# The stores of the activation parts move from SyncE to ScalarE

**Profiler page.** One profiled execution on the slowest core, in us unless ns is written; L12 is line 12 of the kernel. 1 busy time (PEld: TensorE's weight loads), 2 busy tenths in 40 slices (PEclk: granted clock), 3 DMA queues, 4 the chain that ended last, 5 costly groups with the idle time before them and its releaser, 6 DMA issues.

```text
span 2362.7 us, 34413 instructions
## 1 busy us (share of the span) xinstructions
PE 2253.2 (95%) x13423; PEld 1984.9 (84%) x13423; DVE 1620.8 (69%) x2271; ACT 899.3 (38%) x1524; POOL 1034.6 (44%) x811
## 2 busy tenths in 40 slices
PE   7999999999999998888879999989999999999999
PEld 6899878887777888777768999988999998888887
DVE  5666655556573457888878899888998974445653
ACT  4555622222232324444444444444444433233331
POOL 4333312222121346655554666655666630245730
PEclk9999999999999998999998999999999999999999
DMA  8433222222154553444344333353333345686454
GB/s 283 151 126 121 79 86 81 81 81 67 45 183 142 192 184 122 156 139 138 132 161 140 117 118 116 118 181 100 119 118 119 119 158 190 219 289 202 139 177 165
DMA packets 208076, 333.95 MB, mean 141 GB/s; under 512 B 23083, under 2 KB 148679, under 8 KB 205847
## 3 DMA queue, kind: packets, MB, share of 16 engines
q1 hardware_dynamic: 207883, 331.69, 41.5%
q0 software_dynamic: 32, 0.07, 0.0%
HBM read 235.42 MB, written 97.24 MB: 141 GB/s over the span
## 4 chain that ended last, share of the span: by engine, by line
PE 65%; DVE 7%; DMA 5%; issue 4%; POOL 3%; ACT 3%; SPq 0%; DVEq 0%; POOLq 0%; ACTq 0%
PE bank L114 12%; PE bank L115 12%; PE bank L116 12%; PE bank L2803 9%; PE bank L2804 8%; PE bank L2805 8%; DMA late_c_raw<-in_w_ffn_in_dram 3%; DVE late_t L3184 1%; DVE late_s_act L3154 1%; DVE late_t_lo L3129 1%; POOL late_c_raw L3381 1%; POOL late_t_raw L3385 1%; DVE late_t L3187 1%; DMA late_a_raw<-h_parts 1%; ACT late_t_hi L2930 1%
## 5 line engine op out<-in xcount | busy, mean ns | idle before, releaser
L2803 PE MATMUL bank<-late_a_hi,late_b_hi 128*128 128x384 f32 (+1 forms) x1056 | 350.0, 331 | 56.3 <-issue 18.6
L2804 PE MATMUL bank<-late_a_lo,late_b_hi 128*128 128x384 f32 (+1 forms) x1056 | 344.7, 326 | 0.0
L2805 PE MATMUL bank<-late_a_hi,late_b_lo 128*128 128x384 f32 (+1 forms) x1056 | 343.2, 325 | 0.0
L2803 PE MATMUL bank<-late_a_hi,late_t_hi 128*128 128x384 f32 (+1 forms) x792 | 262.9, 332 | 19.6 <-DVE late_gp L3172 8.5
L2803 PEld LDWEIGHTS bank<-late_a_hi,late_b_hi 128*128 128x128 f32 x1056 | 201.7, 191 | 69.1 <-issue 36.3
L2804 PE MATMUL bank<-late_a_lo,late_t_hi 128*128 128x384 f32 (+1 forms) x792 | 258.3, 326 | 0.0
L2805 PE MATMUL bank<-late_a_hi,late_t_lo 128*128 128x384 f32 (+1 forms) x792 | 257.6, 325 | 0.0
L114 PE MATMUL bank<-late_e_hi,late_y_a_hi 128*128 128x512 f32 x616 | 242.1, 393 | 2.1 <-DVE late_e_lo L3202 2.1
L116 PE MATMUL bank<-late_e_hi,late_y_a_lo 128*128 128x512 f32 x616 | 242.6, 394 | 0.0
L115 PE MATMUL bank<-late_e_lo,late_y_a_hi 128*128 128x512 f32 x616 | 241.7, 392 | 0.0
L3379 POOL TENSOR_TENSOR late_t_raw<-late_c_raw 128x512 f32<-128x512 f32 x64 | 84.2, 1315 | 327.9 <-DMA late_c_raw<-in_w_ffn_in_dram 300.4
(11 more groups left out here) (380 smaller groups left out, 5187.1 us busy)
## 6 DMA issues: line engine op xcount, KB each, us to landing
late_c_raw<-in_w_ffn_in_dram SPq DMA_DIRECT2D x64, 1024.0 KB, 5.1
late_y_a_raw<-act_parts SPq DMA_DIRECT2D x77, 512.0 KB, 3.6
late_e_raw<-in_w_down_dram SPq DMA_DIRECT2D x77, 256.0 KB, 4.1
act_parts<-late_s_act SPq DMA_DIRECT2D x22, 768.0 KB, 4.4
att_next_hh<-h_parts SPq DMA_DIRECT2D x16, 1024.0 KB, 4.8
late_d_raw<-in_w_down_dram SPq DMA_DIRECT2D x11, 1024.0 KB, 7.6
late_a_raw<-h_parts SPq DMA_DIRECT2D x14, 768.0 KB, 12.7
act_parts<-late_t SPq DMA_DIRECT2D x22, 384.0 KB, 2.5
```

What stands on the lines that cost most here:

```text
L2803: nc.tensor.matmul(out, w_h, hi[:, c, :], start=first, stop=False, skip_group_check=True)
L2804: nc.tensor.matmul(out, w_h, lo[:, c, :], start=False, stop=False, skip_group_check=True)
L2805: ins_ = nc.tensor.matmul(out, w_l, hi[:, c, :], start=False, stop=last, skip_group_check=True)
```

**Timings so far.**

| what | before |
|---|---|
| time, median of 3 | 2363.3 us |
| profiled execution: time; span | 2364.47 us; 2362.7 us |
| TensorE busy; VectorE; GpSimd; ScalarE | 2253.2; 1620.8; 1034.6; 899.3 us |
| 860 to 1140 us, in group 0: TensorE busy, granted clock | 246.39 of 280 us, 0.98 |
| 1600 to 1880 us, in group 2: TensorE waits that the profile names | 4.1 us in 2 waits |
| 1560 to 1600 us, from group 1 to 2: TensorE waits, longest | 10.2 us in all, 8.4 us |
| 1230 to 1560 us, group 1 with its start: TensorE waits under "issue", longest | 11.9 us in all, 10.2 us |
| SyncE's time to issue one store of activations (L2566, L2567, L2569) | 0.37, 0.47, 0.36 us |

**Computes.**

```
h2 = rms_norm(x, norm_ffn_w)
g, u = split(h2 @ w_ffn_in, 2)                  # 1024 -> 2 x 2816
gp = concat([conv_buf, g], axis=1)
gc = conv_b + gp[0:T]*w0 + gp[1:T+1]*w1 + gp[2:T+2]*w2
x = x + (silu(gc) * u) @ w_down                 # 2816 -> 1024
```

**Change tried.**

`store_act` moves from SyncE's program to ScalarE's. In a step, SyncE called `store_act(before(r))` between the loads for `u=0` and `u=1` of the next step; ScalarE now calls it behind the second SiLU of `r`. The store of the last step, on SyncE behind the first loads of the down projection, comes on ScalarE behind `keep_conv_p()`. Transfers, sizes and semaphores are the same.

```diff
@@ block.sync @@
-        def store_act(r):
...
-            w_made(sp, r, 1)
-            sp.dma_start(a_dram[0:2, i, :, cols].rearrange("m p n -> p m n"), t_of(r)[:, :, 0:G.PH]).then_inc(landed, 16)
-            sp.dma_start(a_dram[2, i, :, cols], act_part(r, 1, 1)).then_inc(landed, 16)
-            w_sums(sp, r, 3)
-            sp.dma_start(a_dram[3:7, i, :, cols].rearrange("m p n -> p m n"),
-                         s_act[:, 0:4 * G.PH].rearrange("p (m n) -> p m n", m=4)).then_inc(landed, 16)
...
                     if r == LAST:
                         load_turn(0)
-                    store_act(before(r))
                     load_b(1, after(r))
...
             load_turn(n)
-        store_act(LAST)
         sp.wait_ge(rows_kept, 3)
@@ block.scalar @@
+        def store_act(r):
...
+            w_made(act, r, 1)
+            act.dma_start(a_dram[0:2, i, :, cols].rearrange("m p n -> p m n"), t_of(r)[:, :, 0:G.PH]).then_inc(landed, 16)
+            act.dma_start(a_dram[2, i, :, cols], act_part(r, 1, 1)).then_inc(landed, 16)
+            w_sums(act, r, 3)
+            act.dma_start(a_dram[3:7, i, :, cols].rearrange("m p n -> p m n"),
+                         s_act[:, 0:4 * G.PH].rearrange("p (m n) -> p m n", m=4)).then_inc(landed, 16)
...
             silu_of(r, 1)
+            store_act(p)
             if nxt is None:
...
         keep_conv_p()
+        store_act(LAST)
         for n in range(RINGS, NDOWN):
```

More of the change, by code:

```diff
@@ L2973, in silu_of @@
             nc.scalar.activation(t_of(r)[:, x, 0:G.TG], t_of(r)[:, x, 0:G.TG], ACT.Silu).then_inc(silu, 1)
+        def store_act(r):
+            if r is None:
+                return
+            G, i = r
+            cols = slice(G.half_col(), G.half_col() + G.PH)
+            landed = act_out[turn(r) % 2]
+            w_made(act, r, 1)
[4 more added lines that the diff above has]
+                         s_act[:, 0:4 * G.PH].rearrange("p (m n) -> p m n", m=4)).then_inc(landed, 16)
         def keep_conv_s():
```

**Effect.** Run time went up by 2.3%.

The kernel takes 2419.34 us (median of 4 runs, 2409.03 to 2422.15) against 2363.84 us: ratio 1.0227, 95% interval 1.0196 to 1.0257. It is slower by 55 us.

The account below looks back on a forecast made before the run. TensorE was taken to bound groups 1 and 2, and a chain of waits through SyncE group 0. Gains of 25 + 10 less 3 us gave 32 us less: 2331 us, range 2311 to 2350.

Parts of the forecast that it names:

- The load goes out earlier and lands before the last product, which then releases GpSimd: Group 0: `late_c_raw`'s load goes out some 13 us earlier, landing well before the unit's last product, which then releases GpSimd.
- Group 0 gets 2.5 of its 3.7 us a step back, 25 us in all: Group 0: of about 3.7 us TensorE idle time a step, 2.5 us come back in ten steps, 25 us.
- At the two changes of group the activations land earlier, 5 us each, 10 us in all: Changes of group: loads queued behind the store of the sums can start about 8 us earlier; 5 us counted for each.
- ScalarE's 1.2 us of issue a step cost 3 us over all steps: ScalarE: three stores a step, 1.2 us, issued ahead of the rounding of the next weights; 3 us allowed over all steps.
- The strongest way to the other side: the delay by ScalarE costs 26 us in groups 1 and 2, 2379 us: Groups 1 and 2: 1.2 us delay in 22 steps, group 0 unchanged; 26 us lost against 10 won; slower: 0.03.

**Why the prediction was wrong.**

The main cause of the 55 us: the early load frees GpSimd's sums of the `u=1` weights at the last product of the unit, and there they run beside VectorE's work on the path to TensorE, which they stretch. In group 0 four taps (the convolution's multiply-adds ahead of the second SiLU) took 6.22 us where they had taken 2.05. In groups 1 and 2 a low part of 128x512 took 1.78 us where it had taken 0.69. With the whole change in place and only GpSimd held back until that low part is made, the kernel took 2369.69 us against 2360.96 before, a ratio of 1.0036 where the change has 1.0227: 45 of the 55 us.

The second cause is ScalarE. It issues the three stores between the second SiLU and the rounding that TensorE's next unit needs. With GpSimd held back, the kernel took 2369.69 us with the stores on ScalarE and 2353.29 with them on SyncE, behind the load: 16.4 us. It is mainly their place that costs, and not the second queue. With SyncE's load made to wait for the sums as before, the stores on ScalarE gave 2398.7 us ahead of the rounding and 2370.01 behind it, and TensorE's waits for `late_t_lo` in 300 us of group 2 went from 10.0 us to none.

Point by point:

- *The load goes out earlier and lands before the last product, which then releases GpSimd.* Right: every one of GpSimd's 262.1 us of idle time ahead of its first sum ended with TensorE.
- *Group 0 gets 2.5 of its 3.7 us a step back, 25 us in all.* This is the step that failed. It asked what the load was holding up, and not what ran while GpSimd waited for it. The wait had kept GpSimd off VectorE's second pair of taps. Released, it made a gap of 4.6 us a step on TensorE, behind which the granted clock was lower (0.73 in the 10 us with the gap, 1.00 in the 10 us before it). Group 0 lost 23.6 us in 8 steps, 13.8 of them as TensorE's idle time and 9.8 as its work at the lower clock. And the gain did not come with the taps left free either: with GpSimd held back and the stores on SyncE, group 0 took 30.5 us a step against 30.9, so 0.4 us came and not 2.5. TensorE's idle time of 3.7 us a step had been read as time that the load held up. With the load out of the way TensorE still waited 29.3 us for VectorE and ScalarE from 930 to 1190 us, where it had waited 30.7; 16.1 of the 29.3 were for `late_gp`, a VectorE result, and had been 10.3. Part of the reason is that holding GpSimd back moved the overlap and did not end it: VectorE's same 265 instructions in eight steps took 224.52 us and not 204.97, because the sums now ran beside the next low parts.
- *At the two changes of group the activations land earlier, 5 us each, 10 us in all.* Right in direction and near in sum, 8.4 us, though as 6.0 and 2.4. TensorE's longest waits there fell from 10.2 to 6.3 us and from 8.4 to 4.4.
- *ScalarE's 1.2 us of issue a step cost 3 us over all steps.* Mis-sized: 16.4 us with GpSimd held back. With the overlap it is more, about 19 us (ratios of 1.0227 and 1.0145 with and without the stores on ScalarE): the later rounding moves the low parts further under GpSimd's sums. In groups 1 and 2 a step took 29.8 us before. It took 30.6 with the early load and the stores on SyncE, and 31.3 to 33.3 us with the change.
- *The strongest way to the other side: the delay by ScalarE costs 26 us in groups 1 and 2, 2379 us.* Groups 1 and 2 did lose, 34.9 us, and ScalarE's delay was part of it. But it left group 0 at its pace, and it had one engine's delay where two engines' overlap was the larger part.

The Trainium skill, "SBUF — State Buffer", section "SBUF: two separate sides", says that VectorE and GpSimd share a pair of ports, that a VectorE operation with two inputs in SBUF against a GpSimd operation that reads SBUF takes it for the whole instruction, and that the other one blocks. The traces agree: the tap of 0.74 us that starts within 0.01 us of GpSimd's 1.29 us sum takes 1.86 us, and ends 0.56 us after that sum. The combinations `late_up<-bank,late_up`, with one input in PSUM, aren't stretched: at 1011.16 us, beside a GpSimd sum, one takes 0.45 us after the change, as at 1015.37 us before it, where GpSimd waits. The kernel before had such overlap too, in another place: at 1002.64 us, beside a sum, a tap of the first pair took 1.40 us. Had this rule been put to GpSimd's new start time, the forecast of a gain in group 0 would hardly have stood.

What stays open: how much the early load would bring in group 0 with GpSimd's sums beside none of VectorE's work was not tried. Not every step of groups 1 and 2 pays the same with the whole change (31.3 or 33.3 us). In one of 33.3 us a wait of 2.1 us on TensorE was followed by 4 us at a granted clock of 0.74; no run separates this part. Nor was it tried whether the stores on ScalarE behind the rounding, with GpSimd held back, would keep all of the gain.

**What to carry to other kernels.**

A wait that goes is also a start that moves: before an engine is freed, look at what the other engines do in the stretch where it will now run. On VectorE and GpSimd above all, a wait on a load can be what keeps their work apart; 45 us came back here by adding a wait. Holding an engine back can also just move the overlap: with the hold VectorE took 224.52 us for work of 204.97. And an idle share of TensorE counts as gain only once it is known what else will be waited for: with the load out of the way and the taps free, TensorE's waits in 260 us of group 0 came to 29.3 us where they had been 30.7. A DMA issue on a compute engine is cheap only where the instruction behind it isn't the next one that TensorE waits for.

**What the runs showed of the hardware.**

- Four VectorE operations of 0.74, 0.28, 0.75 and 0.28 us took 1.86, 1.31, 1.77 and 1.28 us beside four GpSimd operations of 1.26 to 1.62 us. In proportion the shortest suffered most, 0.28 to 1.31 us.
- The low part of 128x512 took 0.69 us alone and 1.78 beside GpSimd; in the same place GpSimd's sum took 2.27 us and not 1.29.
- With the 768 KB store of the sums in front of it in one queue, the load of `late_c_raw` released GpSimd 7.1 us after its issue. With that store in a queue of its own it had landed within 6.4 us, before the last product. That the queue is the reason is likely and not isolated.
- TensorE at a granted clock of 1.00 showed 0.73 in the 10 us that hold a gap of 4.6 us; the matmuls behind it came every 0.24 us and not every 0.13.
- Three stores issued by ScalarE ahead of its next operation put that operation 1.51 us behind the start of the SiLU. Issued behind it in program order, they left it at 0.75 us.
